# Turning input tiles by DMA instead of on TensorE in a hybrid decoder layer

## The diff under test

Tiles 12 to 33 are turned by one transposing DMA each, straight from `xn` to `xnT`. SyncE issues it once the tile is scaled and the last job that read the old content of that half of `xnT` is done. The jobs that read the tile, and the scaling that reuses its place in `xn`, wait for the DMA's semaphore. The first four tiles of a stage are squared and scaled two to a group rather than one.

```diff
@@ stage_groups
-                g, lag = (n, 1) if n < 4 else (len(jobs) - 10 + 2 * (n - 4), 2)
+                g = n // 2 if n < 4 else len(jobs) - 10 + 2 * (n - 4)
                 G[g].append(("sq", j))
                 G[g + 1].append(("sc", j))
                 if x_next(j) is not None:
                     G[g + 2].append(("ldx", x_next(j)))
-                G[min(g + 1 + lag, len(jobs))].append(("tr", j))
+                G[g + (2 if n < 4 else 3)].append(("xt", j))
@@ TensorE, a projection job
-                                wait_read(pe, ("tr", j))
+                                if j < 12:
+                                    wait_read(pe, ("tr", j))
+                                else:
+                                    pe.wait_ge(d_xT[j % 2].h, 16 * ((j - 12) // 2 + 1))
@@ VectorE, scaling
-                    if j >= 2:
+                    if j >= 14:
+                        dve.wait_ge(d_xT[j % 2].h, 16 * ((j - 14) // 2 + 1))
+                    elif j >= 2:
                         dve.wait_ge(t_tr.h, j - 1)
@@ SyncE
+                elif kind == "xt":
+                    j = item[1]
+                    p, i = TILE[j]
+                    sp.wait_ge(v_xn.h, j + 1)
+                    sp.wait_ge(t_proj.h, last_job[p - 2] + 1)
+                    d_xT[j % 2].on(sp.dma_start_transpose(out=xnT[:, p % 2, :, 128 * i:128 * (i + 1)], in_=xn[:, j % 2, :]), 16)
```

More of the change, by code:

```diff
@@ L279, in build_program @@
         d_cs = [sem("d_cs%d" % i) for i in range(2)]
+        d_xT = [sem("d_xT%d" % i) for i in range(2)]
         p_const, p_vv, p_rs, p_vone, p_hp, v_half = sem("p_const"), sem("p_vv"), sem("p_rs"), sem("p_vone"), sem("p_hp"), sem("v_half")
@@ L1175, in piece @@
                         dve.wait_ge(t_gate.h, 4)
-                        dve.wait_ge(t_tr.h, NT)
+                        dve.wait_ge(t_tr.h, 12)
+                        for s_ in range(2):
+                            dve.wait_ge(d_xT[s_].h, 16 * 11)
                         for s_ in range(2):
```

## The computation

```python
def reference(x, ...):                 # x: (4, 4096, 1024) f32
    xn = rms_norm(x, g_mix_norm)
    q, k, v, u = split(xn @ w_in, [512, 1024, 1536])   # w_in: 1024 x 2560
    q, k = partial_rope(q), partial_rope(k)            # 8 heads x 64
    attn = moba_attention(q, k, v)     # causal; own block of 256 and the 3 best past blocks
    conv = conformer_conv(u, ...)      # GLU, depthwise conv(31), LayerNorm, swish
    h = x + concat([attn, conv]) @ w_out
    ff = square(relu(rms_norm(h) @ w_mlp_in))          # 1024 x 4096
    return rms_norm(h + ff @ w_mlp_out, g_final)
```

## Where the time went without the edit

| what | value |
|---|---|
| median of 3 runs | 1028.05 us |
| the profiled execution | 1025.21 us |
| its span, slowest core | 1023.7 us |
| TensorE matmul busy | 978.4 us (96%) |
| VectorE busy | 631.9 us (62%) |
| ScalarE busy | 555.3 us (54%) |
| GpSimd busy | 206.3 us (20%) |
| TensorE in the chain that ended last | 87% |
| DMA in the chain that ended last | 3% |

### Its profile

How to read it: one execution, slowest core, us unless ns; L and a number is a source line. 1 busy time by engine, 2 the same in 40 slices (tenths; PEclk the granted TensorE clock), 3 DMA queues, 4 the chain that set the end, 5 groups by cost and what they waited for, 6 DMA issues and landing times.

```text
span 1023.7 us, 17743 instructions; the slowest of 8 cores (1020.1 to 1023.7 us)
## 1 busy us (share of the span) xinstructions
PE 978.4 (96%) x5250; PEld 466.4 (46%) x5250; DVE 631.9 (62%) x1016; ACT 555.3 (54%) x782; POOL 206.3 (20%) x351
## 2 busy tenths in 40 slices
PE   3989999999999989899989999999999999999997
PEld 2444455455454545455434444444444444444443
DVE  2676456425432234498796858788656665687777
ACT  4645356567766676799995344333333333333553
POOL 2212014203220042210541424030303030100112
PEclk9989999999999999999999999999999999999999
DMA  8988343325341213822598959060606060300034
GB/s 276 310 236 244 113 125 103 126 71 141 98 107 53 62 53 65 166 67 51 130 210 219 173 93 138 1 83 2 83 1 82 1 83 1 41 2 21 21 124 184
DMA packets 77178, 106.50 MB, mean 104 GB/s; under 512 B 25600, under 2 KB 54912, under 8 KB 76544
## 3 DMA queue, kind: packets, MB, share of 16 engines
q1 hardware_dynamic: 55488, 83.76, 29.1%
q0 software_dynamic: 20736, 20.98, 14.8%
q10 hardware_dynamic: 864, 0.65, 0.2%
HBM read 104.44 MB, written 17.63 MB: 119 GB/s over the span
## 4 chain that ended last, share of the span: by engine, by line
PE 87%; DMA 3%; ACT 3%; issue 3%; DVE 2%; SPq 2%; DVEq 0%; POOL 0%; POOLq 0%; ACTq 0%
PE ps_SA L659 11%; PE ps_SA L826 11%; PE ps_JB L820 11%; PE ps_TB L820 11%; PE ps_OJ L682 9%; PE ps_OJ L826 6%; PE ps_SA L802 5%; PE ps_JB L720 5%; PE ps_OJ L720 5%; DMA sb_BIG<-x_loc 3%; ACT sb_BIG L983 2%; PE ps_OJ L715 2%; PE ps_JB L715 2%; PE ps_SA L882 2%; PE ps_JB L682 2%
## 5 line engine op out<-in xcount | busy, mean ns | idle before, releaser
L983 ACT ACTIVATE sb_BIG<-ps_SA 128x1024 bf16<-128x1024 f32 (+1 forms) x288 | 278.0, 998 | 60.1 <-PE ps_SA L659 41.2
L659 PE MATMUL ps_SA<-sb_BIG 80*128 80x512 bf16 (+3 forms) x640 | 174.3, 353 | 8.3 <-ACT sb_BIG L983 6.9
L1014 ACT ACTIVATE sb_BIG<-ps_JB 128x512 f32<-128x512 f32 x64 | 38.1, 596 | 192.3 <-PE ps_JB L820 192.2
L682 PE MATMUL ps_OJ<-sb_BIG 128*128 128x512 bf16 (+3 forms) x512 | 133.6, 351 | 4.4 <-DVE sb_BIG L1324 4.1
L820 PE MATMUL ps_TB<-sb_BIG 128*128 128x512 bf16 x512 | 120.9, 379 | 0.0
L820 PE MATMUL ps_JB<-sb_BIG 128*128 128x512 bf16 x512 | 120.9, 379 | 0.0
L826 PE MATMUL ps_SA<-sb_BIG 128*128 128x512 bf16 x516 | 118.2, 379 | 0.0
L659 PEld LDWEIGHTS ps_SA<-sb_BIG 80*128 80x128 bf16 x640 | 55.5, 98 | 78.5 <-issue 45.0
L826 PEld LDWEIGHTS ps_SA<-sb_BIG 128*128 128x128 bf16 x516 | 50.5, 98 | 60.8
L820 PEld LDWEIGHTS ps_TB<-sb_BIG 128*128 128x128 bf16 x512 | 50.1, 98 | 60.4
L820 PEld LDWEIGHTS ps_JB<-sb_BIG 128*128 128x128 bf16 x512 | 50.0, 98 | 60.6 <-issue 0.4
(11 more groups left out here) (188 smaller groups left out, 1413.6 us busy)
## 6 DMA issues: line engine op xcount, KB each, us to landing
sb_BIG<-x_loc SPq DMA_DIRECT2D x48, 512.0 KB, 6.9
sb_BIG<-w_m POOLq DMA_DIRECT2D x128, 128.0 KB, 5.9
sb_BIG<-w_in SPq DMA_DIRECT2D x10, 1024.0 KB, 14.7
y<-sb_BIG SPq DMA_DIRECT2D x15, 512.0 KB, 2.7
sb_BIG<-r_scratch SPq DMA_DIRECT2D x16, 256.0 KB, 4.2
sb_BIG<-k_scratch SPq DMA_DIRECT2D x8, 512.0 KB, 6.0
k_scratch<-sb_BIG SPq DMA_DIRECT2D x24, 128.0 KB
sb_BIG<-k_scratch SPq DMA_DIRECT2D x8, 384.0 KB, 4.1
```

Of the source, the lines that this page charges most:

```text
L659: ins = pe.matmul(SA[wi % 2][:, col:col + w], lhsT=KA[0:80, n % 2, kt * 128:(kt + 1) * 128], rhs=QP[0:80, c % 2, h, q0:q0 + w], start=True ...
L682: ins = pe.matmul(ob[:, q0:q0 + w], lhsT=VF[:, v0:v0 + 128], rhs=PTb[:, wi % 3, col:col + w], start=(g == 0 and pi == 0), stop=(g == nu - ...
L983: a_exp.on(act.activation(out=PTb[:, wi % 3, 0:w], in_=SA[wi % 2][:, 0:w], func=AF.Exp, scale=0.125))
L1014: a_rl.on(act.activation(out=rl[:, u % 2, :], in_=(JB[1], TB)[u % 2][:], func=AF.Relu))
```

## Measured

The kernel now needs 2.0% more time.

The changed kernel takes 1048.71 us, the median of 4 runs (1047.37 to 1048.86), beside 1028.17 us for the kernel before. The ratio is 1.0199, with a 95% interval of 1.0182 to 1.0217: 20.5 us slower, where 8.5 us faster was forecast. The profiled execution's slowest core spans 1047.0 us.

A forecast was written before the change was run, and what follows sets the result against it. The prediction took TensorE to set the pace from about 100 to 400 us. It summed 1028.05 - 13.5 (transposes removed) + 5 (waits and later key loads) = 1019.5 us, range 1011 to 1030.

The forecast's parts named there:

- TensorE sets the pace, and 176 transposes at 76 ns take 13.5 us from it: From about 100 to 400 us TensorE is busy 47 to 50 of every 50 us; removing its transposes saves 13.5 us.
- What the change adds costs 4 to 5 us: In the three stages, VectorE's waits in the scaling and key loads issued later behind turns together add 4 to 5 us.
- 1.5 us in each of three stages, twice: Charge per stage, once for VectorE's wait in the scaling and once for later key loads; summed as 4 to 5 us.
- Two tiles to a group: Two tiles scaled in one group, two in the next, so the third scaling waits for the first turn; no separate price.
- The first four tiles of a stage have two or three groups to land, which mostly suffices: Before Kn's first job, turns get two or three groups of 3 to 5 us, against a median landing of 5.0 us.
- VectorE stands still in the scaling, since the ring has two tiles, and TensorE's job banks run out: Third scaling of a stage waits for the first turn; VectorE stands 1 to 3 us ahead of the evictions of Ko.
- Turns delay key loads: SyncE issues key loads later behind the turns; charged within the 4 to 5 us that also covers VectorE's wait.
- The other side, near 1034 us, if each of 22 turns held back VectorE and the key loads by 1 us: SyncE issues in order; turns taking 11 us rather than 5 give about 1 us each, near 1034 us; slower 0.19.

## Afterwards

### Why the prediction was wrong

A turn here is one transposing DMA of one tile of 128 x 1024, and a stage is one of the three stretches in which tiles 12 to 33 are prepared. The measured outcome, 20.5 us slower, was built up in steps: each kernel of this table has one thing more than the one above it. The first four have one tile to a group. In us against the kernel before, from the ratios:

| what is in the kernel | against before | step |
|---|---|---|
| transposes and copies of tiles 12 to 33 gone, nothing in their place | -8.0 | -8.0 |
| and 22 turning DMAs issued, nobody waiting for them | -3.7 | +4.3 |
| and the projection jobs waiting for them to land | +10.5 | +14.2 |
| and the scaling waiting for them too | +10.7 | +0.2 |
| and two tiles to a group (the change) | +20.5 | +9.8 |

The intervals of the single runs are 1.1 to 2.5 us to either side, so the steps of 14.2 and 9.8 are clear, that of 4.3 is also outside the intervals, and that of 0.2 is nothing. **The main cause is the closer grouping of squares and scalings: put alone into the kernel before, without one turning DMA, it cost 20.0 us, and taken out of the changed kernel it gave back 9.8; in the last stage it puts the square of the fourth tile ahead of its x load, and TensorE stands 8.1 us behind it. The second cause is that a tile turned by DMA is in place later: turns alone, one tile to a group, cost 10.7 us.** Together the two cost 20.5 us and not 30.7, so they overlap, and a share for each depends on which is put in first: the turns add 10.7 us to the kernel before, but only 0.4 us to the closer grouping.

The 14.2 us were measured with one tile to a group, where a stage's fourth turn is issued one group before the first job that reads it. The change issues it three groups before, and in its trace TensorE stands directly before a turn only once, for 3.1 us. How much of the 14.2 us is in the changed kernel was not run. Its trace has other waits of TensorE at the starts of the stages: 5.3 and 8.1 us for exponentials behind a square that waits for an x load, 4.4 us for an eviction by VectorE behind scalings that wait for turns, and 3.7 us for key loads.

- *TensorE sets the pace, and 176 transposes at 76 ns take 13.5 us from it.* The direction was right, the size was not: without them and without anything in their place the kernel took 1018.0 us beside 1026.0, 8.0 us less. Why the other 5.5 us don't come back was not run. In that trace TensorE waits for key loads for 3.9 us, where it had 0.7, which may be part of it.
- *What the change adds costs 4 to 5 us.* This is the step that failed: it added 28.5 us, from 8.0 us faster to 20.5 us slower. Two things in it were wrong, the closer grouping, which was priced at nothing, and the time that a turn needs before its reader. The working has a slip too: 1.5 us in each of three stages, twice, is 9 us, and the sum took 5; with 9 it would have given 1023.6 us, still far from what was measured.
- *Two tiles to a group* had no price in the sum; it was read only as what makes the third scaling wait for the first turn. Put alone into the kernel before, with TensorE's transposes, it cost 20.0 us. The square of the last stage's fourth tile waits 6.7 us for an x load that can only be issued once the stage's first tile is scaled, ScalarE runs in order, and TensorE then waits 7.1 us for an exponential. With only the last stage of the changed kernel back at one tile to a group it took 1037.6 us, 9.1 us less and level with the turns alone (1036.9), so what the grouping adds to the turns lies in that stage. In the first two stages the grouping alone cost 4.3 and 3.3 us, but added nothing clear to the turns.
- *The first four tiles of a stage have two or three groups to land, which mostly suffices.* A turn lands 5 to 6 us after its issue, about as forecast, and in the changed kernel TensorE stood before one only once. But a tile's whole way is square, scaling, issue in SyncE's order, and landing, four times over, next to the stage's loads. With turns and one tile to a group, the fourth tile was scaled at 100.2 us, issued at 101.5 and landed at 106.4, and the first K job that reads these tiles stood 8.4 us before it. From the end of the scaling to the tile in place that is 5.4 us; by TensorE and a copy it was 1.7 in the kernel before. When TensorE and VectorE kept the first four tiles of each stage and DMAs turned only the other ten, nobody waited for a turn and the kernel took 1025.9 us, as before the change. So the turns do not cost alike wherever they stand.
- *VectorE stands still in the scaling, since the ring has two tiles, and TensorE's job banks run out.* The wait was there and longer than said, 2.1 to 5.5 us each and 21.9 us in six waits, and once TensorE waited 4.4 us for an eviction behind it. Most of it had slack: with the scaling freed from it the ratio fell by 0.26% (2.7 us, inside the intervals) with two tiles to a group, and by 0.02% with one. In the first of these TensorE waited for turns for 6.9 us in place of 3.1: it stood for the same landings a little later.
- *Turns delay key loads.* By themselves issue and traffic of the turns cost 4.3 us. The sum's 4 to 5 us match it, but were meant for VectorE's wait as well, so that is luck.
- *The other side, near 1034 us, if each of 22 turns held back VectorE and the key loads by 1 us.* The sign was right, but by its own terms this is 1028.05 - 13.5 + 22 = 1036.6 us, and not the picture of 22 turns that cost alike: with ten turns away from the starts of the stages the kernel was no slower than before.

The long waits also cost clock. From 280 to 312 us the changed kernel's TensorE is busy 23.5 us of 32 at a mean granted clock of 0.84, a mixture of its two levels of 2.4 and 1.2 GHz, where before it was busy 31.9 at 1.00; it had stood for 8.1 us there. With two tiles to a group alone, the 10 us in which its wait of 7.1 us ended ran at 0.50 throughout, the lower level; with the turns alone, the clock was 0.59 where the wait of 8.4 us was. The rows of the three kernels in this order, each the stretch, its length, busy us and count of PE, PEld, DVE, ACT and POOL, then the granted clock, the DMA share and GB/s:

```profile
280.00:312.00 32.00, 23.46 (x107) 9.96 (x106) 9.40 (x26) 18.66 (x24) 10.59 (x16) 0.84 0.55 128
...
290.00:300.00 10.00, 7.77 (x30) 3.71 (x31) 1.99 (x3) 4.04 (x6) 5.78 (x6) 0.50 0.17 32
...
100.00:110.00 10.00, 3.58 (x13) 1.87 (x14) 0.75 (x1) 0.18 (x1) 0.00 (x0) 0.59 0.85 235
```

An estimate from the second line: 7.8 us of matmuls at half clock are 3.9 us at full clock, so the slower clock costs another 3.9 us there. With the wait of 7.1 us this makes 11.0 of the 13.9 us by which that stage grew. The Trainium skill, "TensorE: Matmul & The Clock Gate", Part 1, says that the array is throttled by default and that activity releases it. The trace agrees: the changed kernel's clock is 0.88 from 175 to 205 us and 0.84 from 280 to 312, where the waits are, and 1.00 from 205 to 250 us, where TensorE is busy 44.9 us of 45.

The Trainium skill, "DMA: Bandwidth & Descriptors", Rules for kernel authors, advises to issue a DMA early and wait on its semaphore late. Two runs agree: with the ten turns away from the starts of the stages nobody waited for one, and with all 22 turns, one tile to a group, the waits of the jobs for them cost 14.2 us.

### What to carry to other kernels

A transposing DMA takes work from TensorE but put 5.4 us between the end of the scaling and the reader, where TensorE and a copy took 1.7; use it for tiles whose reader is far off, and count the time from the first square to the first reader and not only from issue to landing. When a change also moves items closer together, price that by itself: follow each moved item to the buffer it needs, here a load that waits for a buffer that the stage's first tile has only just given back. And the longest wait in a trace need not be the cost: take it away alone before believing it.

### What the runs showed of the hardware that was not expected

- A turn of 128 x 1024 bf16 weighs on the DMA engines. The queue's rows (packets, MB, share of 16 engines), before and after:

```profile
q1 hardware_dynamic: 55488, 83.76, 29.1%
...
q1 hardware_dynamic: 78720, 89.53, 33.5%
```

  That is 1056 packets a turn, and (0.335 x 1047.0 - 0.291 x 1023.7) / 22 = 2.4 us of all 16 engines for each tile of 256 KB. The kernel with 22 turns that nobody waits for, beside the one with none (33.4% of 1021.7 us, 29.5% of 1015.9), gives 1.9 us.
- An issue of a turn mostly holds SyncE for 1.27 us, but up to 4.80 us beside x loads, and what stands behind it in SyncE's order waits as long. In that trace a key load was the next issue, and TensorE waited 5.6 us for it.
- The Trainium skill, "VectorE: DVE Perf Modes", The three transpose paths, gives 1309 ns for a 128x128 bf16 block by DMA and 390 ns on TensorE. Here eight blocks by one DMA landed in 5.8 us (median), 0.7 us a block, and on TensorE a block's record is 219 ns and its place in the pipeline 76 ns. The order of the two is the same; the figures differ, and those of this case's traces decide here.
